# Last pair's features woven into the scan's first pair, whose loads have a home of their own; B and K side by side and turned together; a ring of 21 slots

## The chip, the cores and the metric

One Trainium2 chip, eight of its cores, one program. Each core computes 64 of the 512 latent positions (and, redundantly, what it needs of the rest) in fp32. The metric is the device time of the slowest core, in microseconds (us). The profile and the trace are of one execution, of its slowest core (core 6).

## What is computed

One block of a diffusion generator: an adaLN-modulated input projection split among chunked gMLP (A), bidirectional RWKV-7 (B) and neighbourhood attention (C), then an output projection, a squared-ReLU MLP, and two residual LayerNorms. The part that the change touches is B:

```python
def wkv_scan(r, w, k, v, a, b, s0):
    def step(s, inp):
        r_t, w_t, k_t, v_t, a_t, b_t = inp
        sa = jnp.einsum('dbhvk,dbhk->dbhv', s, a_t)
        s = s * w_t[..., None, :] + sa[..., :, None] * b_t[..., None, :] + v_t[..., :, None] * k_t[..., None, :]
        return s, jnp.einsum('dbhvk,dbhk->dbhv', s, r_t)
...
    y_c, s_ctx = bidir_wkv(*pc[:6], s0)
    y_l, _ = bidir_wkv(*pl[:6], s_ctx)
...
        mix_l = jnp.matmul(jnp.concatenate([ya_l, yb_l, yc_l], axis=-1), w_out[l])
        xl = layer_norm(ALPHA * xl + g1 * mix_l, ln1_g[l], ln1_b[l])
        xl = layer_norm(ALPHA * xl + g2 * sq_relu_mlp(xl * (1.0 + sc2) + sh2, w_up[l], w_down[l]),
                        ln2_g[l], ln2_b[l])
```

## The kernel before

Every engine has one instruction stream written out by hand, and each waits for the others by semaphores. The 12 heads of B are 6 pairs (128 partitions each). Sequences are cut into chunks of T = 64 positions; a core has 12 forward and 5 backward chunks, 17 "instances". The stages that matter here, in order of time:

- **Features of a pair** (`for j in range(BPAIRS)`, PE L1158 on, ScalarE L1521 on, VectorE L1914 on). TensorE multiplies the pair's two input tiles (L874 to L876) between small products: `rates` (L1049), `norms` (L1059), `norms_spread` (L1068), the bonus (L1176), and the strictly triangular products `lt` and `lw` (`blocks`, L1076). VectorE convolves, sums the decays (L1873), and scales the vectors (L1947 to L1952, signal `scaled`). ScalarE stores them to DRAM: A, B, K and the lower blocks in `hatd`, receptances in `readd`, values, bonus and gates in `valued`. In the last pair (j = 5) there is no next tile, so TensorE has no other work there.
- **Solve.** SP writes the 32x32 diagonal blocks of `lt`/`lw` to DRAM (`gather`, L648), loads them by block (`solve`, L665), GpSimd inverts them by forward substitution (L841 to L847), and SP stores the inverses (`scatter`, L656). SP's order is `gather(j)`, `scatter(j-1)`, `solve(j)`; one solve at a time.
- **Scan of a pair** (PE L1258 on). It loads the pair's vectors (`load_vectors`, L674), the lower blocks and inverses (`load_blocks`, L698, L687, L690), and the turned inverses (`load_turned_blocks`). First stage, in the order of `FIRST_STAGE`: `inv` (L1125), `vt` (values turned, L1084), `gk` (L1076, copied by VectorE L1902), `rr` (L1141), `gv`, `invT` (L1153, copied by VectorE L1911), `at`. Then `zz` and `w` by groups of instances, with B and K turned onto the other axis between them (`keys_turned`, L1093, copied by VectorE L2065, second heads by ScalarE L1624), then the transfer matrices `tr` and `nk` (L1294, L1301), and `rc` (L1309). From pair 1 on, the chain over chunks of the pair before (L1203, L1210) is interleaved, and in pairs 1 to 4 a quarter of a modulation matrix is multiplied by rows (`row_piece`, L1102), whose 1 MB pieces SP loads (L602) eight a pair.
- The first 12 products of pair 0's first stage (`EARLY`) stand in the last pair's features, between the bonus and `lt`: PE L1179, VectorE L1943. Pair 0's vectors, and all its blocks, are loaded by SP in j = 4, after the last input weight piece is used (`used1`); pair 1's in j = 5, after `gather(5)`.
- **Tail.** SP prefetches 13 of the 16 `w_out` pieces (1 MB each) in pair 5, then waits for the gate rows (`F["gates"]`, L800), which ScalarE stores after its scan loop, and only then issues the rest: 131 pieces of `w_out`, `w_up` and `w_down` in a ring of 19 slots (12 + 1, 3 freed early, 3 freed late).

## Time and profile before

| | us |
|---|---|
| median of 3 runs | 1639.09 (1585.28 to 1646.74) |
| the profiled execution, its own time | 1578.94 |
| its span, core 6 | 1577.2 (the other cores 1563.8 to 1575.3) |

| engine | busy us | share |
|---|---|---|
| PE | 1290.5 | 82% |
| DVE | 608.7 | 39% |
| ACT | 308.1 | 20% |
| POOL | 366.0 | 23% |

The page's chain of work that ended last gives PE 52% and DMA 35% of the span. In its 40 slices (39.4 us each), TensorE is busy 5 to 9 tenths in the nine from 789 to 1143 us (the last features and the scan), and DMA is 9 tenths busy from 1183 us nearly to the end. A row of the timeline has the start, the length, the engine, the line, the operation and its shape; brackets give idle time and who ended it. Clock is the granted TensorE clock as a share of full speed.

### The profile page before, as it was taken

To read this page: it belongs to the slowest core of one execution; us is meant where nothing else is said; L and a number is where in the kernel's file an instruction comes from. 1 tells how busy PE (TensorE), PEld (TensorE's weight loads), DVE (VectorE), ACT (ScalarE), POOL (GpSimd) and SP (SyncE) were. 2 spreads that over 40 slices of the span, in tenths; PEclk is the share of its full clock that TensorE was granted. 3 is DMA by queue.
4 is the path that set the end of the run, shared out by engine and by line. 5 is a ranking of instruction groups with operands and counts; after the bars stand their busy time and mean duration, and the time that the engine had idled before them with its cause. 6 is when DMAs were issued, how large, how long until landed. Compare 5 with 4: busy or idle time off the path is not lost.

```text
span 1577.2 us, 25802 instructions; the slowest of 8 cores (1563.8 to 1577.2 us)
## 1 busy us (share of the span) xinstructions
PE 1290.5 (82%) x11117; PEld 871.7 (55%) x11117; DVE 608.7 (39%) x1044; ACT 308.1 (20%) x553; POOL 366.0 (23%) x436
## 2 busy tenths in 40 slices
PE   3678898999889999999957888987868777666665
PEld 0246687999569888888856566767422111111111
DVE  0224664564763458776772344334340000000001
ACT  0123310111721233433322313332000000000000
POOL 1100233341043009687586550000000000000000
PEclk9989999999989999999967989898888888899999
DMA  9996967664841143334347786659689999999996
GB/s 299 328 329 236 290 219 231 220 221 140 280 127 59 49 130 130 86 93 144 102 131 223 236 298 212 198 190 331 61 265 347 336 347 333 336 342 341 344 341 223
DMA packets 110864, 360.67 MB, mean 229 GB/s; under 512 B 47180, under 2 KB 50776, under 8 KB 84128
## 3 DMA queue, kind: packets, MB, share of 16 engines
q1 hardware_dynamic: 89608, 300.08, 58.2%
q10 hardware_dynamic: 21144, 58.95, 12.1%
q8 instruction: 88, 1.44, 0.4%
q14 instruction: 24, 0.20, 0.1%
HBM read 336.92 MB, written 22.07 MB: 228 GB/s over the span
## 4 chain that ended last, share of the span: by engine, by line
PE 52%; DMA 35%; DVE 6%; issue 4%; ACT 1%; SPq 1%; another core or an unknown queue 1%; ACTq 0%; DVEq 0%
DMA buf<-w_up 12%; DMA buf<-w_down 11%; PE bank L874 9%; PE bank L875 9%; PE bank L876 9%; DMA buf<-ada 6%; PE bank L1076 5%; PE bank L1241 2%; PE bank L1102 2%; PE bank L1084 2%; PE bank L1093 2%; DMA gate_rows<-buf 2%; PE bank L1049 2%; PE bank L961 1%; PE bank L1052 1%
## 5 line engine op out<-in xcount | busy, mean ns | idle before, releaser
L1241 PE MATMUL bank<-buf 128*64 128x512 f32 x1152 | 306.5, 661 | 117.0 <-DMA buf<-w_down 57.5
L874 PE MATMUL bank<-buf 128*128 128x330 f32 (+1 forms) x832 | 296.1, 356 | 2.4 <-DVE buf L1707 1.7
L875 PE MATMUL bank<-buf 128*128 128x330 f32 (+1 forms) x832 | 288.9, 347 | 0.0
L876 PE MATMUL bank<-buf 128*128 128x330 f32 (+1 forms) x832 | 288.5, 347 | 0.0
L1241 PEld LDWEIGHTS bank<-buf 128*64 128x64 f32 x1152 | 76.7, 146 | 330.8 <-DMA buf<-w_down 113.5
L874 PEld LDWEIGHTS bank<-buf 128*128 128x128 f32 x832 | 160.6, 193 | 24.7 <-issue 12.6
L875 PEld LDWEIGHTS bank<-buf 128*128 128x128 f32 x832 | 160.9, 193 | 7.6
L876 PEld LDWEIGHTS bank<-buf 128*128 128x128 f32 x832 | 159.9, 192 | 9.1
L2101 DVE TENSOR_TENSOR buf<-bank,buf 128x512 f32<-128x512 f32 x4 | 2.8, 692 | 393.7 <-PE bank L1241 393.5
L823 POOL CAST buf<-buf 128x1024 fp32r<-128x1024 f32 x30 | 36.8, 1228 | 380.9 <-DMA buf<-wst 380.9
L846 POOL TENSOR_TENSOR buf<-buf 68x30 f32<-68x30 f32 (+9 forms) x180 | 120.2, 668 | 14.1
L845 POOL TENSOR_TENSOR buf<-buf 68x30 f32<-68x30 f32 (+9 forms) x180 | 115.3, 640 | 14.1
L1733 DVE TENSOR_TENSOR buf<-buf 128x1024 fp32r<-128x1024 f32 (+2 forms) x70 | 79.2, 1147 | 80.1 <-ACT buf L1390 79.4
L1721 DVE SCALAR_TENSOR_TENSOR buf<-buf 128x1024 f32<-128x1024 f32 x60 | 91.9, 1569 | 25.5 <-DMA buf<-adarows 25.4
L1383 ACT COPY buf<-bank 128x384 f32<-128x384 f32 (+3 forms) x106 | 47.6, 465 | 270.1 <-PE bank L1012 77.3
L1076 PE MATMUL bank<-buf 64*64 64x64 f32 x2328 | 88.7, 234 | 12.3 <-issue 6.2
L1076 PEld LDWEIGHTS bank<-buf 64*64 64x64 f32 x2328 | 82.3, 149 | 29.2 <-issue 22.8
L961 PE MATMUL bank<-buf 128*32 128x512 f32 x256 | 50.0, 869 | 50.5 <-DMA buf<-ada 50.4
L825 POOL TENSOR_TENSOR buf<-buf 128x1024 fp32r<-128x1024 f32 x30 | 80.6, 2687 | 2.4
L1390 ACT CAST buf<-buf 128x1024 fp32r<-128x1024 f32 (+2 forms) x70 | 66.9, 973 | 42.9 <-DMA buf<-wst 13.9
L1649 ACT ACTIVATE buf<-bank 128x512 f32<-128x512 f32 x8 | 4.8, 597 | 299.0 <-PE bank L1241 299.0
L961 PEld LDWEIGHTS bank<-buf 128*32 128x32 f32 x256 | 6.0, 127 | 83.8 <-DMA buf<-ada 72.4
(239 smaller groups left out, 1417.8 us busy)
## 6 DMA issues: line engine op xcount, KB each, us to landing
buf<-w_up SPq DMA_DIRECT2D x64, 1024.0 KB, 32.9
buf<-w_down SPq DMA_DIRECT2D x64, 1024.0 KB, 33.3
buf<-ada SPq DMA_DIRECT2D x32, 1024.0 KB, 10.1
buf<-adaquarters SPq DMA_DIRECT2D x32, 1024.0 KB, 15.8
buf<-adarows ACTq DMA_DIRECT2D x60, 512.0 KB, 6.4
buf<-wst SPq DMA_DIRECT2D x52, 512.0 KB, 5.4
buf<-w_out SPq DMA_DIRECT2D x16, 1024.0 KB, 18.5
scaled_keys<-buf ACTq DMA_DIRECT2D x24, 544.0 KB, 4.9
```

The source lines that it names most:

```text
L825: G.tensor_tensor(wl[slot], raw[slot], wh[slot].bitcast(F32), ALU.subtract).then_inc(split_p, 1)
L845: step(G.tensor_tensor(part, a[:, k + 1:, k:k + 1].to_broadcast(shape), a[:, k:k + 1, 0:k].to_broadcast(shape), ALU.mult))
L846: step(G.tensor_tensor(a[:, k + 1:, 0:k], a[:, k + 1:, 0:k], part, ALU.add))
L874: pe.matmul(dst, wh[slot][:, c], high, start=k == 0, stop=False)
L875: pe.matmul(dst, wh[slot][:, c], rest, start=False, stop=False)
L876: mm = pe.matmul(dst, wl[slot][:, c], high, start=False, stop=k == KT - 1)
L961: mm = pe.matmul(banks[ROWS_BANK + c][32 * u:32 * u + 32, :], csil32[:, k, :], ring0[b][:, 512 * u:512 * u + 512], start=part == 0, stop=p ...
L1076: mm = pe.matmul(bank[hs, T * n:T * n + T], lhs[hs, left(i)], rhs[hs, right(i)], start=True, stop=True)
L1241: mm = pe.matmul(dst[hs, :], lhs, piece[:, columns(b, h)], start=first, stop=last_one)
L1390: S_.copy(wh[slot][:, w], raw[slot][:, w]).then_inc(high_a, 1)
L1721: ins = V.scalar_tensor_tensor(part, rring[i % RINGR], csil[:, k, 0:1], part, ALU.mult, ALU.add)
L1733: V.tensor_tensor(wl[slot][:, w], raw[slot][:, w], wh[slot][:, w].bitcast(F32), ALU.subtract).then_inc(split_v, 1)
```

## The change

It does four things.

1. **The last pair's features go into pair 0's scan.** The loops over features end at pair 4; for pair 5 only convolution, sums and norms (VectorE) and rates (ScalarE, PE) stay ahead. `EARLY` is gone: the rest of pair 5's features stands at fixed places of pair 0's scan on each engine. Its banks change (6 and 7 instead of 4, 5, 6).
2. **Loads have a home of their own.** A, values, lower blocks and inverses of even pairs go to `aside`, which no first-phase buffer overlaps, so pair 0's are loaded in j = 3; its keys, receptances and turned blocks in j = 4, and there also all of pair 1's; pair 2's vectors and keys in j = 5. `load_vectors` is split into `load_vectors` and `load_keys`.
3. **B and K side by side.** T5 and HK are the two halves of each 128-wide instance of one buffer `TK`; one store and one load move both, and `keys_turned` is one `transpose` of 128x128 per instance (17 a pair) where there were two products with the identity (34).
4. **Ring of 21 slots**: 14 pieces in the ring (before 12), slot 14 in `aside`. The reserve of `dynamic_dma_scratch_size` goes from its default to 1024 bytes.

```diff
-RING2, FREED_EARLY, FREED_LATE = 12, 4, 3
+RING2, ROWS_FROM, FREED_EARLY, FREED_LATE = 14, 3, 4, 3
...
-        T0, T1, T5, HK = (f0(IW) for _ in range(4))
+        T0, T1 = (f0(IW) for _ in range(2))
+        TK = f0(2 * IW)
+        T5, HK = (TK.rearrange("p (i x t) -> p i x t", x=2, t=T)[:, :, x, :] for x in range(2))
...
+        aside = fc(2 * IW + TOK + NI * BASE)
+        AE, cVE, LTs, X = aside[:, 0:IW], aside[:, IW:IW + TOK], aside[:, IW + TOK:2 * IW + TOK], aside[:, 2 * IW + TOK:]
+        raw2.append(aside[:, 0:PIECE2])
+        vectors = ((AE, ring2[:, PIECE2:PIECE2 + 2 * IW], cVE), (AH, BKH, cV))
...
             def load_vectors(j):
-                sp.wait_ge(F["stored"], 80 * (j + 1))
+                sp.wait_ge(F["stored"], 64 * (j + 1))
+                if j > 1:
+                    there(sp, ("at", j - 2, 2))
+                ah, _, cv = vectors[j % 2]
+                sp.dma_start(ah, hatd[j, 0]).then_inc(vectors_loaded[j % 2], 16)
+                sp.dma_start(cv, valued[j, :, 0:TOK]).then_inc(vectors_loaded[j % 2], 16)
+
+            def load_keys(j):
                 if j > 1:
                     there(sp, ("bk", j - 2, 4))
-                    there(sp, ("at", j - 2, 2))
                     ready(sp, ("rr", j - 2, 0))
-                for to, n in zip(vectors[j % 2], (0, 1, 2)):
-                    sp.dma_start(to, hatd[j, n]).then_inc(vectors_loaded[j % 2], 16)
-                sp.dma_start(vectors[j % 2][3], valued[j, :, 0:TOK]).then_inc(vectors_loaded[j % 2], 16)
+                sp.dma_start(vectors[j % 2][1], bkd[j]).then_inc(keys_loaded[j % 2], 16)
...
                 gather(j)
-                if j + 2 == BPAIRS:
-
-                    sp.wait_ge(used1, N1)
-                    sp.dma_start(masks, small_masks).then_inc(R["masks"], 16)
+                if j + 3 == BPAIRS:
                     load_vectors(0)
                     load_blocks(0)
+                if j + 2 == BPAIRS:
+
+                    sp.wait_ge(used1, N1)
+                    load_keys(0)
+                    sp.dma_start(masks, small_masks).then_inc(R["masks"], 16)
                     load_turned_blocks(0)
-                if j + 1 == BPAIRS:
                     load_vectors(1)
+                    load_keys(1)
                     load_blocks(1)
                     load_late(0)
                     load_turned_blocks(1)
-                    sp.wait_ge(F["stored"], 16 * 5 * BPAIRS)
+                if j + 1 == BPAIRS:
+                    load_vectors(2)
+                    load_keys(2)
+                    sp.wait_ge(F["stored"], 16 * 4 * BPAIRS)
...
-                    for n in range(RING2 - 1):
+                    for n in range(ROWS_FROM + RINGW):
                         piece2(n)
                     features_stored(sp)
-                    for n in range(RING2 - 1, RING2 + 1):
+                    for n in range(ROWS_FROM + RINGW, RING2):
                         piece2(n)
...
                 for n, i in enumerate(instances_turned(f)):
-                    for hs, src in zip(heads, vectors[j % 2][1:3]):
-                        mm = pe.matmul(bank[hs, P * n:P * n + P], src[:, inst(i)], ident, start=True, stop=True)
+                    mm = pe.transpose(bank[:, P * n:P * n + P], vectors[j % 2][1][:, P * i:P * i + P], ident)
...
+            last = BPAIRS - 1
+            pe.wait_ge(F["bias"], last + 1)
+            rates("rw", last, TW, 0)
+            rates("ra", last, TA, 1)
             for j in range(BPAIRS):
                 rows = 8 * j - 8 if 1 <= j <= ROWS_WHOLE // 8 else None
                 for n, ((name, g), _) in enumerate(FIRST_STAGE):
-                    if j or n >= EARLY:
-                        first_product(j, name, g)
+                    first_product(j, name, g)
+                    if j == 0 and (name, g) == ("vt", 1):
+                        pe.wait_ge(F["squares"], last + 1)
+                        norms(last)
+                    if j == 0 and (name, g) == ("gk", 2):
+                        norms_spread(last)
+                    if j == 0 and (name, g) == ("gv", 2):
+                        bonus_and_gate(last)
...
                     if g == 0:
+                        if j == 0:
+                            lower_blocks(last, 0, 1)
...
+                    if j == 0 and g < 2:
+                        lower_blocks(last, g + 1, g + 2)
+                if j == 0:
+                    upper_blocks(last)
```

On ScalarE, of pair 5, `store_scaled` (three DMAs, before four) stands in pair 0's scan between the copies of groups 1 and 2 of `zz` and `w`, `store_late` after group 2, and `store_lower` after the second heads' copy.

What this does to the order on TensorE, from the last pair's norms on. Before, norms (L1059) and their spreading (L1068) and the bonus (L1176, L1177) come first, then `inv` (L1125), `vt` (L1084), `gk` (L1076), `rr` (L1141), `gv` together with `lt` and `lw` (L1076), `invT` (L1153), `at` (L1084):

```order
L1059 MATMUL bank<-buf 128x2 x6
L1068 MATMUL bank<-buf 64x128 x12
L1176 MATMUL bank<-buf 128x64
L1177 MATMUL bank<-buf 128x64
L1125 MATMUL bank<-buf 64x32 x34
L1084 MATMUL bank<-buf 64x64 x24
L1076 MATMUL bank<-buf 64x64 x34
L1141 MATMUL bank<-buf 64x64 x8
L1076 MATMUL bank<-buf 64x64 x92
L1153 MATMUL bank<-buf 32x32 x34
L1084 MATMUL bank<-buf 64x64 x34
```

In the changed kernel `inv` is L1164, `vt` and `at` L1115, norms L1082, spreading L1093, `gk`, `gv` and `zz` L1107, `rr` L1180, the bonus L1099 and L1100, `invT` L1192:

```order
L1164 MATMUL bank<-buf 64x32 x34
L1115 MATMUL bank<-buf 64x64 x24
L1082 MATMUL bank<-buf 128x2 x6
L1107 MATMUL bank<-buf 64x64 x34
L1093 MATMUL bank<-buf 64x128 x12
L1180 MATMUL bank<-buf 64x64 x8
L1107 MATMUL bank<-buf 64x64 x34
L1099 MATMUL bank<-buf 128x64
L1100 MATMUL bank<-buf 128x64
L1192 MATMUL bank<-buf 32x32 x34
L1115 MATMUL bank<-buf 64x64 x34
L1107 MATMUL bank<-buf 64x64 x24
```

`inv` and `vt` moved ahead of the norms, `gk` ahead of the spreading; `lt` and `lw` (58 of the 92 rows of L1076) are gone from here and stand behind the turning of B and K.

VectorE in the same place. Before, the bonus (L1929 to L1931), the clearing of XT (L1936), the normed keys (L1939), the copies of `gk` and `rr` (L1902, L1905), the scaling (L1947 on):

```order
L1929 TENSOR_TENSOR buf<-buf 128x768
L1929 TENSOR_TENSOR buf<-buf 128x320
L1930 TENSOR_TENSOR buf<-buf 128x64
L1931 SCALAR_TENSOR_TENSOR buf<-buf 128x64
L1936 MEMSET buf 128x1088
L1939 SCALAR_TENSOR_TENSOR buf<-buf,bank 128x384 x2
L1902 TENSOR_TENSOR buf<-bank,buf 128x384 x2
L1902 TENSOR_TENSOR buf<-bank,buf 128x320
L1905 TENSOR_TENSOR buf<-bank,buf 128x256
L1947 SCALAR_TENSOR_TENSOR buf<-buf 128x768
```

Changed, clearing is L2068, the copies L1970 and L1973, normed keys L2004, scaling L2008 and L2012 on, the bonus L1997 to L1999:

```order
L2068 MEMSET buf 128x1088
L1970 TENSOR_TENSOR buf<-bank,buf 128x384 x2
L1970 TENSOR_TENSOR buf<-bank,buf 128x320
L2004 SCALAR_TENSOR_TENSOR buf<-buf,bank 128x384 x2
L2008 SCALAR_TENSOR_TENSOR buf<-buf 128x12x64
L2008 SCALAR_TENSOR_TENSOR buf<-buf 128x5x64
L1997 TENSOR_TENSOR buf<-buf 128x12x64
L1997 TENSOR_TENSOR buf<-buf 128x5x64
L1998 TENSOR_TENSOR buf<-buf 128x64
L1999 SCALAR_TENSOR_TENSOR buf<-buf 128x64
L1973 TENSOR_TENSOR buf<-bank,buf 128x256
L2012 SCALAR_TENSOR_TENSOR buf<-buf 128x768
```

The copies of `gk` moved ahead of the normed keys and the bonus; the instructions are the same ones.

## Rows read from the trace of the kernel before

**Rows 1.** Timeline of PE, last pair's features to pair 1: start us, us, what [idle before].
```profile
797.37 2.83 PE L1068 MATMUL bank<-buf 128*64 128x128 f32 x24 [9.09 <-DVE buf L1927]
...
821.07 5.62 PE L1076 MATMUL bank<-buf 64*64 64x64 f32 x116 [6.10 <-DVE buf L1952]
...
829.75 0.52 PE L1076 MATMUL bank<-buf 64*64 64x64 f32 x12
...
842.44 1.42 PE L1294 MATMUL bank<-buf 64*64 64x64 f32 x24 [2.28 <-ACT buf L1624]
...
856.37 2.77 PE L1125 MATMUL bank<-buf 32*64 32x32 f32 x48 [7.17 <-DMA buf<-inverse_blocks]
...
868.17 1.06 PE L1102 MATMUL bank<-buf 128*32 128x512 f32 x8
```

**Rows 2.** Timeline of PE: starts of pair 2 and pair 5, and pair 5's last product.
```profile
911.25 1.59 PE L1125 MATMUL bank<-buf 32*64 32x32 f32 x48
...
1068.88 1.59 PE L1125 MATMUL bank<-buf 32*64 32x32 f32 x48
...
1118.15 0.45 PE L1309 MATMUL bank<-buf 64*64 64x64 f32 x8
```

**Rows 3.** Timeline of SP, DMA issues from pair 5's features to pair 3.
```profile
789.61 1.38 SPq L674 DMA_DIRECT2D buf<-scaled_keys  x3
...
801.55 0.30 SPq L687 DMA_DIRECT2D buf<-turned_inverse_blocks  x1
...
830.49 0.32 SPq L656 DMA_DIRECT2D inverse_blocks<-buf  x1
...
848.27 0.37 SPq L698 DMA_DIRECT2D buf<-scaled_keys  x1
...
857.19 5.19 SPq L602 DMA_DIRECT2D buf<-adaquarters  x8
...
889.37 0.50 SPq L698 DMA_DIRECT2D buf<-scaled_keys  x1
...
934.06 0.34 SPq L698 DMA_DIRECT2D buf<-scaled_keys  x1
```

**Rows 4.** VectorE in two stretches: length, busy (instructions), TensorE's clock, DMA share, GB/s.
```profile
797.20:821.00 23.80, 14.52 (x20) 0.64 0.23 54
821.00:829.40 8.40, 6.44 (x23) 0.73 0.71 274
```

**Rows 5.** Timeline of PE: six turned blocks of 128x128 of one attention pair.
```profile
352.70 0.87 PE L1005 MATMUL bank<-buf 128*128 128x128 f32 x6
```

**Rows 6.** Groups by line in 830:856: B and K of pair 0 turned.
```profile
L1093 PE MATMUL bank<-buf 128*64 128x128 f32 x68 | 4.4, 277 | 0.0
```

**Rows 7.** Timeline of ScalarE's queue: three stores of pair 5.
```profile
823.17 2.48 ACTq L1570 DMA_DIRECT2D scaled_keys<-buf  x3
```

**Rows 8.** Three solves: length, busy of PE PEld DVE ACT POOL, clock, DMA, GB/s.
```profile
652.90:705.60 52.70, 52.34 (x387) 44.88 (x386) 40.75 (x61) 19.42 (x32) 47.91 (x62) 1.00 0.28 93
785.30:830.50 45.20, 27.89 (x578) 26.04 (x576) 32.30 (x60) 13.85 (x29) 40.40 (x62) 0.66 0.47 139
840.80:877.90 37.10, 26.69 (x524) 21.66 (x526) 13.66 (x34) 4.36 (x9) 32.33 (x62) 0.77 0.87 281
```

**Rows 9.** Timeline of SP in the tail: weight pieces and gate rows.
```profile
1062.77 14.94 SPq L757 DMA_DIRECT2D buf<-w_out  x13
...
1148.16 2.58 SPq L790 DMA_DIRECT2D buf<-gate_rows  x4
...
1258.38 24.03 SPq L754 DMA_DIRECT2D buf<-w_up  x8
```

**Rows 10.** Chain of waits, 1100:1165: start us, us, what.
```profile
1123.10 24.98 DMA gate_rows<-buf
```

**Rows 11.** PE in two stretches: length, busy (instructions), granted clock, DMA share, GB/s.
```profile
780.00:800.00 20.00, 10.91 (x58) 0.70 0.64 180
857.00:911.00 54.00, 47.02 (x905) 0.85 0.83 264
```

286 lines of the change are left out of this document (167 added, 119 removed).

## The prediction

> **What bounds the kernel now.** I read the tail first, then the scan, then the place where features and scan meet. In the tail SP issues eight weight pieces in 24.03 us, 3.0 us for each, and this goes on to the end [rows 9]: from 1151 us the time is that of the 131 pieces not yet issued. What lets them start is the gate rows: ScalarE stores them as soon as its scan loop is over, they take from 1123.10 to 1148.08 [rows 10], and SP waits for them before anything else (its gate rows at 1148.16 [rows 9]). So whatever ends the scan earlier moves the whole tail earlier, and each further piece that is issued before this wait takes 3.0 us off the end.
>
> The scan runs pair after pair: pair 1 starts at 856.37, pair 2 at 911.25, pair 5 at 1068.88, and the last product of pair 5 ends at 1118.6 [rows 1, 2]. That is 54.9 us for pair 1 and 52.5 for each of pairs 2 to 4, with TensorE busy 47.0 of 54 us [rows 11]: within a pair, TensorE's own work is most of the path.
>
> Where features and scan meet it isn't. TensorE idles 9.09 us for the norms, 6.10 us for the scaled vectors, 2.28 us for the second heads, and 7.17 us for pair 1's inverse blocks, which SP issued only at 848.27 [rows 1, 3]. VectorE, which it waits for, is itself busy only 14.52 of 23.8 us there [rows 4]: it waits for `gk` while TensorE sits behind it in a fixed order.
>
> **Pair 0 up to `zz`.** Norms stay where they are in time: `inv` and `vt` now fill part of the 9.09 us and VectorE isn't ready for norms before. From 797.2 on VectorE has the same 14.52 us of work up to the scaled vectors [rows 4], in another order. If it never waited it would be done at 811.7; if it waited as before (9.3 us), at 821.0. I take 3 us of waits (the spreading, 2.83 us [rows 1], now stands behind `gk` on TensorE, and the keys' load stands behind `gather(4)`): 814.7. The first copy of `invT` is 0.7 us more (I take a third of the 2.15 us that all six need, an estimate from the 6.44 us busy of the second stretch [rows 4], in which they lie). `zz` starts at 815.4 where it started at 829.75 [rows 1]: 14.3 us earlier, bounds 8 and 17.
>
> **From `zz` to `tr`** there were 12.7 us (829.75 to 842.44 [rows 1]). Turning B and K took 4.4 us in 68 records [rows 6]. Six transposes of 128x128 take 0.87 us [rows 5]; less one record's length (0.28) that is 0.12 us apiece, so 17 take 2.0 us, and 2.3 with the ends of three groups. That saves 2.1 us a pair; it is worth nothing where ScalarE's copies, which run beside it, end last, so its bounds are 0 and 2.4. Against it, ScalarE now issues pair 5's stores between its copies: three such took 2.48 us, and a smaller one followed [rows 7]. I take 3 us, bounds 0 and 4. `tr` starts at 815.4 + 12.7 - 2.1 + 3 = 829.0.
>
> **From `tr` to pair 1.** `tr`, `nk` and `rc` took from 842.44 to about 849.2 (856.37 less the 7.17 idle [rows 1]), 6.8 us. The `lt` and `lw` products, 5.62 us before [rows 1], now stand between them, all but the first group (1.2), which lies under the wait for the second heads: 4.4 us. Pair 1 could start at 840.2. Its blocks no longer hold it: their loads follow pair 0's turned blocks, issued at 801.55 before [rows 3] and no later now, 25 us ahead and more. What hid behind the 7.17 us wait comes out with it; nothing else was late. So pair 1 starts 16.2 us earlier.
>
> **What is late next.** Two things don't move. GpSimd's solve of pair 3 ends at 830.5 [rows 8], SP stores it at 830.49 and can load the next only then [rows 3]; SP's new wait in front of this, pair 1's turned blocks for the last `w` of pair 0, ends near 822, so it costs nothing, but if it ended after 830.5 every microsecond would be one of the solve. `gather(5)` needs that load, and the row pieces (857.19 [rows 3]) stand behind it. Four loads (pair 2's) stand between instead of pair 1's, so I put the rows at 847, 10 us earlier for a pair that starts 16.2 earlier. The first row product came 11.8 us after the pair's start (868.17 [rows 1]) and 11.0 after the issue. How much of this 11.0 the transfer needs isn't shown: the cost is 0 to 6 us, I take 4.
>
> Pair 1 then ends at 840.2 + 54.9 - 2.1 + 4 = 897.0. But pair 2's inverse blocks stand behind `scatter(4)` and `solve(5)` on SP: the solve ends at 877.9 as before [rows 8], and the load, at 889.37 before [rows 3], is about 3 us earlier because pair 2's vectors are already there: 886.4. Pair 1's took 8.1 us from issue to use [rows 1, 3]; with the rows on the queues I take 12. Pair 2 starts at 898.4, 12.8 us earlier than at 911.25. Pair 3's come at 934.06 [rows 3] plus 12, 946; pair 2 ends at 898.4 + 52.5 - 2.1 = 948.8, so nothing waits there. Pairs 2 to 5 each save 2.1: 8.4 us. The scan ends 21.2 us earlier.
>
> **The tail.** 14 pieces instead of 13 are issued before the wait for the gate rows: 3.0 us. The other new slot is issued behind that wait, when DMA is the bound anyway: 0, and 3.0 if it were not. **At nothing:** the loads of pair 0 in j = 3 (seven issues of some 0.45 us on SP, before the next `scatter`) lie under a solve of 52.7 us [rows 8], 3 us if they don't; the strided T5 and HK lie under the tile products in pairs 0 to 4, and in pair 5 a tenth more on the 14.52 us would be 1.5; the smaller reserve concerns DMAs issued by GpSimd, and GpSimd issues none.
>
> **Sum:** 21.2 + 3.0 = 24.2 us. The span goes from 1577.2 to 1553.0, the execution's own time from 1578.94 to 1554.7; I say 1555. The median of the runs shown, 1639.09, is 60 us above this profiled execution and their fastest, 1585.28, is 6 above. The trace has one execution and doesn't say at which of these levels a later run lies; at the median's, the same saving gives 1614.9.
>
> **The rivals.**
>
> *The solves get in the way.* A solve took 52.7 us where VectorE was busy 40.75 of it, 45.2 with 32.30, and 37.1 with 13.66 [rows 8]. VectorE is busier at pair 0's end now. Were the solve of pair 4 to take 52.7 instead of 37.1, pair 2's blocks would come 15.6 us later, at 914.0, 2.8 later than before; with 8.4 and 3.0 gained, 8.6 us remain: 1570. Were pair 5's as slow, pair 3 would start at 934.06 + 31.2 + 12 = 977, 13 late, and with 6.3 and 3.0 gained it is 1583. Against it: the denser VectorE work is over by 830, before that solve begins (840). *SBUF — State Buffer* of the Trainium skill (Who interferes with whom) says that VectorE and GpSimd share one pair of ports as an exclusive lock, also for VectorE instructions with two SBUF inputs; the three solves agree with that. By that rule the moved work slows the solve of pair 3 no more than before, since it is the same work in the same solve.
>
> *More comes through.* If neither rows nor blocks hold pairs 1 and 2, the gain is 16.2 + 5 x 2.1 + 3.0 = 29.7, and 32.7 if ScalarE's stores lie beside something: 1546 to 1549. For it: each of the two holds is 4 us or less by my own count. Against it: GpSimd's solve fills the time to 877.9 [rows 8], whatever the others do.
>
> *Slower: TensorE's clock.* It was granted at 0.85 in pair 1, and at 0.70 in the stretch with the long idle [rows 11]. TensorE has about 47 us of work a pair; at 0.70 that is 47 x (0.85/0.70 - 1) = 10 us more, 50 over five pairs: 1555 + 50 = 1605, over the time before. It decides from a mean of 0.77 on, where the loss (4.8 a pair) reaches the gain. For it: the pairs are denser at the start and their products fewer. Against it: there is less idle time, not more.
>
> *It doesn't do what it says:* TensorE waits for VectorE at `zz` until 829 as before. Then 7.2 from the loads, 10.5 from turning and 3.0 remain less the stores' 3, and rows and blocks hold nothing: 1561. It lies inside the likeliest case's range.
>
> **How the numbers follow.** The likeliest (with the last one) 0.57, its own range 1546 to 1565: 9 us either way, from zz's bounds (8 to 17), the rows (0 to 6), and turning (0 to 2.4 in five pairs). Solves 0.19, more 0.19, clock 0.05. Two per cent (31.6 us; about what a measurement of this kernel can tell from no change) below 1578.94 is 1547.4: half of "more" and 0.07 of the likeliest reach it, 0.17. Slower by over 2% is 1610.5, within reach of the clock alone: 0.04. No change within 2%: 0.79. The range is 1541 to 1620: down to "more" with the full 2.4 for turning, up over the solves' 1583 and to the median's level, 1614.9, and 5 us beyond.
>
> **What would show it.** `zz` of pair 0 at 815, `tr` at 829, pair 1 at 840 with no idle for inverse blocks before it; turning 2.3 us a pair; the first row product of pair 1 behind an idle of some 4 us; pair 2 at 898, idle for inverse blocks before it; the wait for the gate rows ended near 1127; 14 pieces before it. I am wrong if VectorE still waits 9 us in 797 to 821, if a solve is longer than 45 us after 840, if pair 3 waits for its blocks, or if pairs 2 to 5 are as long as before, since ScalarE and not TensorE then ends last between `zz` and `tr`.

## The result, and the profile of the changed kernel

The changed kernel takes 1581.27 us in the median of 15 runs (lowest 1569.72), the kernel before, timed beside it, 1598.02. The ratio is 0.9900, with a 95% interval of 0.9878 to 0.9922: 16 us faster (12 to 20), which is within 2%. Forecast were 24. As a time, 1555 us were forecast, 26 less than came out, and most of that is the level and not the change: the forecast set out from the profiled execution's 1578.94 us, 19 us below the median of 1598.02, and the saving is 7 to 8 us short. The profiled execution of the changed kernel took 1582.1 us.

In it, core 3 is the slowest. The list of the cores says first that this core stands apart: before, the eight cores spanned 1563.8 to 1577.2 us, now 1537.0 to 1580.3. The mean fell by 10.2 us, the highest rose by 3.1.

```profile
core 2: 1566.0 us, clock 0.926
core 3: 1580.3 us, clock 0.914
core 4: 1562.8 us, clock 0.935
core 5: 1537.0 us, clock 0.947
```

On the page, GpSimd's solves (L868, L869) are now on the chain of work that ended last, with 12% of the span, where they had no share before:

```profile
DMA 40%; PE 36%; POOL 12%; issue 6%; DVE 4%; SPq 1%; ACT 1%; ACTq 0%; DVEq 0%; POOLq 0%
```

**Where features and scan meet.** TensorE's timeline on core 3, which answers to [rows 1, 2] (L1107 are block products, L1334 is `tr`, L1164 the start of a pair, L1141 a row piece). This core begins the last pair's rates 15.9 us later than core 6 did before, so its times are compared from there.

```profile
824.14 0.69 PE L1099 MATMUL bank<-buf 128*128 128x64 f32 x2 [4.15 <-DVE buf L1999]
...
831.26 1.61 PE L1107 MATMUL bank<-buf 64*64 64x64 f32 x48 [0.56 <-DVE buf L1979]
...
840.68 1.54 PE L1334 MATMUL bank<-buf 64*64 64x64 f32 x24 [1.55 <-ACT buf L1691]
...
850.02 1.59 PE L1164 MATMUL bank<-buf 32*64 32x32 f32 x48
...
873.76 1.94 PE L1141 MATMUL bank<-buf 128*32 128x512 f32 x8 [15.26 <-DMA buf<-adaquarters]
...
913.29 1.59 PE L1164 MATMUL bank<-buf 32*64 32x32 f32 x48
```

`zz` starts at 831.26, which is 815.3 on core 6's clock (forecast 815.4). Nothing is idle ahead of pair 1, which starts at 850.02, or 834.1 (forecast 840.2, before 856.37). Then comes the surprise: 15.26 us idle for the first row piece.

SP's timeline shows why ([rows 3] before):

```profile
844.29 0.31 SPq L667 DMA_DIRECT2D inverse_blocks<-buf  x1
...
849.76 0.25 SPq L676 DMA_DIRECT2D buf<-diagonal_blocks  x1
...
855.19 0.32 SPq L659 DMA_DIRECT2D diagonal_blocks<-buf  x1
...
861.26 5.67 SPq L613 DMA_DIRECT2D buf<-adaquarters  x8
...
896.82 0.34 SPq L713 DMA_DIRECT2D buf<-scaled_decays  x1
```

The solve of pair 3 ends just before 844.29; its blocks' store, the next solve's load, `gather(5)`, which waits until that load has landed, and pair 2's vectors and keys all stand ahead of the row pieces. These are issued at 861.26, 11.2 us after pair 1's start, where they were issued 0.8 us after it before; they need another 12.5 us. Before, the first of them landed 6.1 us after its issue (core 6) and TensorE took it 11.0 us after; now it takes 12.5 us (core 3), behind pair 2's vectors and keys, 2.1 MB in four loads. The views of the eight pieces, before and now:

```profile
DMA to landing us min/median/max: 6.1/13.9/22.4
```
```profile
DMA to landing us min/median/max: 12.5/21.1/29.1
```

On all cores the first piece landed after 5.3 to 7.8 us before and takes 8.6 to 12.5 us now.

**At the scan's end.** Further down the same timeline of TensorE, in the middle of pair 5's `tr`, a wait stands without a releaser ("issue": for nothing that the profile shows), where [rows 2] had `tr` run through to 1118.15:

```profile
1112.44 0.46 PE L1334 MATMUL bank<-buf 64*64 64x64 f32 x3 [1.38 <-issue]
1130.10 0.90 PE L1334 MATMUL bank<-buf 64*64 64x64 f32 x11 [17.20 <-issue]
```

The gate rows are stored at 1133.60 and issued by SP at 1156.58 (before 1148.16 [rows 9]). Cores 0, 4 and 6 have such waits too, of 4.7, 17.5 and 8.8 us; before, no core had one of over 4.5 us in pair 5, or of over 3 us in this place.

**All cores, stage by stage.** Means over the eight cores of one profiled execution each, in us, from the starts in TensorE's and SP's timelines. Runs in which one die was disturbed are left out of all means over runs, here and below. The last pair's rates start where column 2 begins; up to there the changed kernel took 783.4 us and the kernel before 780.8, and the other runs lie between 778 and 786, so this difference isn't told from scatter. "Changed again" is the changed kernel on the chip and in the job of the last experiments.

| | rates to pair 1 | pair 1 | pairs 2 to 4 | pair 5 to first `w_out` product | to SP's gate rows | to the end |
|---|---|---|---|---|---|---|
| before | 78.3 | 50.9 | 154.3 | 51.0 | 23.5 | 431.9 |
| changed | 54.5 | 62.9 | 146.0 | 57.2 | 23.2 | 433.4 |
| changed again | 55.3 | 61.9 | 146.2 | 55.7 | 18.9 | 429.8 |

Three questions come out of it: what the row pieces cost, what holds TensorE in pair 5, and whether the transposes and the fourteenth piece bring what was forecast.

### The profile page after: what moved, and what is told of

Read it like the earlier page. It is cut to its first block, busy times and chain, and to the rows that moved or that the text cites. A ratio compares the mean times of both kernels' runs of the same rounds, so it can differ in the third digit from the quotient of the medians.

```text
span 1580.3 us, 25180 instructions; the slowest of 8 cores (1537.0 to 1580.3 us)
## 1 busy us (share of the span) xinstructions
PE 1270.7 (80%) x10811; PEld 870.5 (55%) x10811; DVE 609.7 (39%) x1044; ACT 307.4 (19%) x553; POOL 362.1 (23%) x436
## 3 DMA queue, kind: packets, MB, share of 16 engines
q8 instruction: 86, 1.41, 0.4%
## 4 chain that ended last, share of the span: by engine, by line
DMA 40%; PE 36%; POOL 12%; issue 6%; DVE 4%; SPq 1%; ACT 1%; ACTq 0%; DVEq 0%; POOLq 0%
DMA buf<-w_up 12%; DMA buf<-w_down 12%; DMA buf<-ada 6%; PE bank L897 6%; PE bank L898 6%; POOL buf L869 6%; PE bank L899 6%; POOL buf L868 5%; PE bank L1107 3%; DMA buf<-diagonal_blocks 2%; PE bank L1141 2%; DMA gate_rows<-buf 1%; PE bank L984 1%; PE bank L1115 1%; DMA buf<-adarows 1%
## 5 line engine op out<-in xcount | busy, mean ns | idle before, releaser
L1269 PE MATMUL bank<-buf 128*64 128x512 f32 x1152 | 285.2, 621 | 131.3 <-DMA buf<-w_down 66.1
L897 PE MATMUL bank<-buf 128*128 128x330 f32 (+1 forms) x832 | 300.4, 361 | 4.1 <-DVE buf L1775 2.6
L898 PE MATMUL bank<-buf 128*128 128x330 f32 (+1 forms) x832 | 293.6, 353 | 0.0
L899 PE MATMUL bank<-buf 128*128 128x330 f32 (+1 forms) x832 | 292.9, 352 | 0.0
L1269 PEld LDWEIGHTS bank<-buf 128*64 128x64 f32 x1152 | 73.4, 140 | 328.0 <-DMA buf<-w_down 118.0
L897 PEld LDWEIGHTS bank<-buf 128*128 128x128 f32 x832 | 165.4, 199 | 26.1 <-issue 12.6
L899 PEld LDWEIGHTS bank<-buf 128*128 128x128 f32 x832 | 165.2, 199 | 8.3
L898 PEld LDWEIGHTS bank<-buf 128*128 128x128 f32 x832 | 165.9, 199 | 7.0
L869 POOL TENSOR_TENSOR buf<-buf 68x30 f32<-68x30 f32 (+9 forms) x180 | 121.6, 675 | 14.1
L868 POOL TENSOR_TENSOR buf<-buf 68x30 f32<-68x30 f32 (+9 forms) x180 | 112.3, 624 | 14.1
L1107 PEld LDWEIGHTS bank<-buf 64*64 64x64 f32 x2328 | 81.0, 146 | 23.0 <-issue 22.0
L1107 PE MATMUL bank<-buf 64*64 64x64 f32 x2328 | 88.2, 232 | 5.3 <-issue 4.7
```

Source lines behind the costliest of these rows:

```text
L868: step(G.tensor_tensor(part, a[:, k + 1:, k:k + 1].to_broadcast(shape), a[:, k:k + 1, 0:k].to_broadcast(shape), ALU.mult))
L869: step(G.tensor_tensor(a[:, k + 1:, 0:k], a[:, k + 1:, 0:k], part, ALU.add))
L897: pe.matmul(dst, wh[slot][:, c], high, start=k == 0, stop=False)
L898: pe.matmul(dst, wh[slot][:, c], rest, start=False, stop=False)
L899: mm = pe.matmul(dst, wl[slot][:, c], high, start=False, stop=k == KT - 1)
L1107: mm = pe.matmul(bank[hs, T * n:T * n + T], lhs[hs, left(i)], rhs[hs, right(i)], start=True, stop=True)
```

## The experiments

All are the changed kernel with the edit shown, except where another is named; ratios are to the kernel before on the same chip. They ran in three jobs, each on a chip of its own: the two products, the late row pieces, the small loads behind the gate rows and the piece less in the first; the runs on rows first, loads back, small loads behind pair 4 and gates early in the second; the last four in the third.

### B and K turned by two products again

```diff
-                    mm = pe.transpose(bank[:, P * n:P * n + P], vectors[j % 2][1][:, P * i:P * i + P], ident)
+                    for x, hs in enumerate(heads):
+                        mm = pe.matmul(bank[hs, P * n:P * n + P], vectors[j % 2][1][:, of_pair(x)(i)], ident, start=True, stop=True)
```

> The changed kernel with B and K turned by two products per block again (68 and not 34 instructions per half pair), all else kept. Theory A (TensorE's own work ends last between zz and tr): pairs 2 to 5, 52.3, 50.3, 49.0 us in the changed kernel's profile, are 2.1 us longer each, and pair 0 and 1 too, so the ratio to before rises from 0.990 to about 0.997 (12 us of 1598). Theory B (ScalarE's copies end last, so the transposes bring nothing): pair lengths and ratio as in the changed kernel, 0.990. In either case TensorE executes 204 more instructions before the scan's end, so the places at which it waits for nothing the trace shows (issue) move: if the 17 us waits of pair 5 depend on where its instructions are fetched, they are elsewhere or gone.

Ratio 0.9921 (0.9889 to 0.9953). The groups by line over pair 0's turning on core 3, first of the changed kernel, then of this one:

```profile
L1132 PE MATMUL bank<-buf 128*128 128x128 f32 x17 | 2.6, 286 | 0.1
```
```profile
L1133 PE MATMUL bank<-buf 128*64 128x128 f32 x68 | 4.4, 277 | 0.0
```

The turning itself is 1.8 us dearer, as in [rows 6]. In pairs 2 to 4 TensorE works on it for 13.4 us on the mean of the cores, against 8.0 in the mean of the eight profiles that have the transposes with these pairs untouched: 1.8 us a pair. But the three pairs take 149.1 us together, against 146.7 (143.1 to 148.7): 0.8 us a pair, not 2.1, and that from one profile, where those eight scatter by 2 us. The turning products alone over pairs 2 to 4 on core 3, first of the changed kernel, then of this one (length, busy and instructions of PE and PEld, granted clock, DMA share, GB/s):

```profile
913.30:1064.90 151.60, 7.54 (x51) 5.40 (x51) 0.84 0.72 234
```
```profile
897.70:1049.90 152.20, 13.12 (x204) 10.95 (x204) 0.93 0.74 241
```

Neither theory's mechanism holds. TensorE's saving doesn't come through whole, against A. But it isn't waited for at ScalarE's copy of the second heads either, against B: ahead of `tr` in pair 0, core 3 waits 1.44 us for the copy here and 1.55 us in the changed kernel (the row at 840.68), and in pairs 2 to 4 it is 1.3 and 1.6 us on the mean. What is larger with the transposes is the idle time without a releaser (10.7 us in pairs 2 to 4, 8.0 here) and the time of the other products (120.7 and 119.7 us), and the granted clock over these pairs is lower, 0.87 to 0.89 against 0.92. Why is open. The run's time can't decide it: over the mean of the cores and the runs it is 17.6 us below the kernel before on its chip, where "changed again" is 20.4 below, but pair 5 gets shorter here (51.9 us) because its waits moved. From pair 5's `zz` on, one core has a wait without a releaser of over 4.7 us (9.39, core 6); the changed kernel has four.

### Pair 1's first four row pieces later

```diff
-                    if rows is not None and n in ROW_AFTER:
+                    if rows is not None and j > 1 and n in ROW_AFTER:
                         row_piece(rows + ROW_AFTER.index(n))
+                    if j == 1 and n == ROWS_TURNED_AFTER:
+                        for i in range(4):
+                            row_piece(rows + i)
```

> The changed kernel with the first four row pieces of pair 1 taken after the last of the first products and not after four of them in between; nothing else moved. Theory A (the row pieces, issued 11 us after pair 1's start, are the new wait: 11 to 19 us idle on every core): the idle falls to some 4 us, pair 1 is shorter by 11 us, then pair 2 waits for its inverse blocks, which stand behind the solve of pair 4 (issued at 896.8, 12 us to land), so pair 2 starts 4 to 8 us earlier: ratio 0.986 to 0.987. Theory B (the blocks of pair 2 or the work behind them end last anyway): pair 1's idle goes to an idle of the same length before pair 2, ratio 0.990.

Ratio 0.9895 (0.9860 to 0.9930). The longest idle for a row piece, pairs 1 and 2 taken together, is 2.0 to 10.2 us (mean 5.4, was 14.9), and pair 1 takes 58.6 us instead of 61.9 and 62.9. So the idle is real, but 9.5 us less of it is worth 3 to 4: on core 3 the next three pieces each bring an idle of their own (1.90, 1.32 and 1.39 us), as they land one by one. Nearer to A in kind, to B in size; the ratio cannot tell.

### Pair 1's row pieces issued earlier as well

```diff
+        lowd2 = [internal("diagonal_blocks_" + n, (BLOCKS, BASE * BASE)) for n in ("even", "odd")]
...
-                if j:
-                    sp.wait_ge(F["blocks"], 16 * j)
+                if j > 1:
+                    sp.wait_ge(F["blocks"], 16 * (j - 1))
...
                 if j + 1 == BPAIRS:
-                    load_vectors(2)
-                    load_keys(2)
...
                     for i in range(8):
                         whole_row(sp, i)
+                    load_vectors(2)
+                    load_keys(2)
```

> The changed kernel with three edits to pair 1's row pieces: diagonal_blocks is two buffers in turn, so that gather(5) no longer waits for the landing of solve(4)'s load; the row pieces are issued ahead of pair 2's vectors and keys; and the first four are taken after the last of the first products, as in the run on that alone. Theory A (SP's order behind the solve of pair 3 makes the row pieces late, and pair 2's blocks, behind the solve of pair 4, are the next bound): rows issued 4 to 6 us earlier against the last pair's rates, idle for them under 3 us on the mean of the cores (14.9 in the changed kernel, 5.4 with the late place alone), pair 2 starts 6 to 7 us earlier than in the changed kernel and waits 0 to 3 us for its inverse blocks; ratio 0.985 to 0.987. Theory B (what TensorE has left in pair 1 fills the time): pair 2 starts 3 us earlier, as with the late place alone, 0.989.

Ratio 0.9885 (0.9839 to 0.9931). In pair 1 no core is idle for a row piece now, and in pair 2 it is 0.5 to 3.8 us. The first piece lands 4.9 to 6.2 us after its issue, where it took 8.6 to 12.5 behind pair 2's vectors and keys. What took the idle's place stands in TensorE's timeline at the start of pair 2 (core 3):

```profile
903.69 2.77 PE L1165 MATMUL bank<-buf 32*64 32x32 f32 x48 [12.14 <-DMA buf<-inverse_blocks]
```

and on every core (3.6 to 12.1 us). From pair 1's start to pair 2's it is 58.0 us, 0.6 less than in the run before: theory A's mechanism, B's time. Pair 2's blocks hang on GpSimd's solve of pair 4, whatever the row pieces do. So the row pieces hold TensorE for 15 us, of which at most 5 can be had.

### Pair 1's loads where they were before

```diff
                     load_turned_blocks(0)
+                if j + 1 == BPAIRS:
                     load_vectors(1)
                     load_keys(1)
                     load_blocks(1)
                     load_late(0)
                     load_turned_blocks(1)
-                if j + 1 == BPAIRS:
```

> The changed kernel with the loads of pair 1 (vectors, keys, blocks, turned blocks) issued behind gather(5), where the kernel before had them, and not behind pair 0's. Theory A (the woven features and the early loads belong together: gather(5) now needs products of pair 0, so loads behind it come at 859 on the profile's core and not at 838): pair 1 starts 16 to 20 us later than in the changed kernel (63 to 67 us after pair 0's start instead of 47) with an idle for the inverse blocks, its rows are issued 6 to 8 us later, and pair 1 itself is 10 us shorter as its row pieces are no longer late: ratio 0.994 to 0.998, most of the change's gain gone. Theory B (the loads' place matters little, since the row pieces are late anyway): pair 2 starts as in the changed kernel, 0.990.

Ratio 0.9980 (0.9953 to 1.0008). Rates to pair 1 take 75.6 us (54.5 and 55.3 in the changed kernel), with an idle on every core of 17.5 to 24.2 us; core 3:

```profile
863.95 2.77 PE L1164 MATMUL bank<-buf 32*64 32x32 f32 x48 [24.22 <-DMA buf<-inverse_blocks]
```

Pair 1 takes 53.6 us. Theory A: weaving alone gives nearly nothing, because `gather(5)` moved behind pair 0's products and takes with it all that stands behind it on SP.

### One weight piece less ahead of the gate rows

```diff
-                    for n in range(ROWS_FROM + RINGW, RING2):
+                    for n in range(ROWS_FROM + RINGW, RING2 - 1):
...
-            for n in range(RING2, N2):
+            for n in range(RING2 - 1, N2):
```

> The changed kernel with 13 and not 14 weight pieces issued before the wait for the gate rows. Theory A (the tail is bound by each core's own DMA, 3.0 us a piece): 3.0 us slower than the changed kernel, ratio 0.992. Theory B (a core that comes early moves its pieces more slowly, as in the changed kernel's profile, where the time from the gate rows' issue to the end is 444 us on the earliest and 424 on the latest core): no more than 1 us, ratio 0.990. Theory C (the 14th piece still lands when pair 5 is at work and holds up TensorE's instructions): faster than the changed kernel, 0.985.

Ratio 0.9917 (0.9891 to 0.9944). From the gate rows to the end it is 432.5 us on the mean of the cores; the five other profiles of the three jobs with 14 pieces and the small loads and the store where they were have 428.5 to 430.8 (changed again 429.8). Some 3 us for a piece: theory A, though the changed kernel's first profile, on another chip, had 433.4, and the ratio's interval holds that of the changed kernel (0.9900), so only the stage says it. TensorE's waits in pair 5 are there with 13 pieces as well (13.2, 6.3 and 12.0 us on cores 1, 5 and 6), so C is out.

### The small loads moved: behind the gate rows, and behind pair 4's variance

Two runs. The tokens' and normalisation rows' loads (`xtok`, `lnrows`) stood here:

```diff
-            sp.dma_start(xr, xtok).then_inc(E["x"], 16)
-            over_halves(lng, lnrows[0], E["rows"])
-            over_halves(lnb, lnrows[1], E["rows"])
             there(sp, ("zz", last, 2))
...
             gate_row(grow2, 1, E["gate2"])
+            sp.dma_start(xr, xtok).then_inc(E["x"], 16)
+            over_halves(lng, lnrows[0], E["rows"])
+            over_halves(lnb, lnrows[1], E["rows"])
```

> The changed kernel with the loads of the tokens (512 KB) and of the normalisation's rows (four of 256 KB to 64 partitions each) issued behind the gate rows and not at the end of pair 5. Theory A (TensorE's waits of 4 to 17 us without a releaser in pair 5, on cores 0, 3, 4 and 6 of the changed kernel's profile, come from these loads, which keep the DMA engines 0.7 to 0.9 busy at 26 to 44 GB/s just then): these waits are at most 4 us on all cores, the slowest core is 5 us above the mean of the cores and not 12 to 20, ratio 0.982 to 0.985. Theory B (they come from the weight pieces that land before): they stay, ratio 0.990 or, as these loads now stand before the last pieces, 0.992.

Ratio 0.9899 (0.9867 to 0.9930). No wait without a releaser of over 4.7 us is left in pair 5, which takes 50.1 us to the first `w_out` product (57.2 and 55.7): 6 us. They come back from the gate rows to the end: 439.8 us, 10 more than 429.8. That the small loads alone cause the waits isn't shown by this one profile: on core 4 of the changed kernel the 17.53 us ended at 1101.03, and its small loads were issued at 1103.38. There the last weight pieces were landing, at 39 GB/s between 1080 and 1090 us. The other run keeps the loads ahead of the gate rows:

```diff
+            ready(sp, ("var", last - 1))
             sp.dma_start(xr, xtok).then_inc(E["x"], 16)
```

> The changed kernel with the small loads (tokens, normalisation rows) issued once pair 4's variance is copied, when TensorE's last products that the gate rows' store waits for are over, and ahead of the gate rows as before. Theory A (these loads hold TensorE's instructions in tr of pair 5, 4 to 18 us on some 3 cores in 8, and in the run with them behind the gate rows they only cost their own time in the tail, 7 to 10 us): no wait without releaser of over 4.7 us between zz of pair 5 and the store of the gate rows; from the last pair's rates to the gate rows' issue 4 to 7 us less on the mean of the cores than the 338 to 343 of the changed kernel; the tail after it as long as in the changed kernel (429 to 433 us on the mean); the slowest core 9 and not 13 us above the mean; ratio 0.984 to 0.987. Theory B (the small loads now lie beside the gate rows' own store and slow it by as much): gate rows no earlier, 0.990.

Ratio 0.9886 (0.9847 to 0.9925). From `zz` of pair 5 on the waits are gone here too (49.2 us to the product), but the gate rows now come 30.6 us after the first product, not 19 to 23: theory B. The small loads and the gate rows' store slow each other. That pointed at the store. (Times of a core are counted from its own first instruction; that they can be set side by side between cores is taken for granted here.) In the changed kernel's profile, core 2, the neighbour of core 3, stores its gate rows just ahead of core 3's wait (ScalarE's timeline of core 2):

```profile
1100.45 1.76 ACTq L1700 DMA_DIRECT2D gate_rows<-buf  x2
```

and its DMA queues in the 27 us from 1099 us on (packets, MB, share of 16 engines) hold 4128 packets with 0.02 MB in them, two stores of 2048 elements of 4 bytes each:

```profile
q10 hardware_dynamic: 4128, 0.02, 17.7%
```

Meanwhile core 3's DMA share is 0.88 at 43 GB/s and then 0.73 at 105, against 1.00 at 326 while the weight pieces land (length, busy and instructions of PE, PEld, DVE, ACT and POOL, granted clock, share, GB/s):

```profile
1080.00:1090.00 10.00, 5.93 (x157) 5.69 (x154) 4.17 (x10) 1.42 (x4) 0.00 (x0) 0.66 1.00 326
...
1110.00:1120.00 10.00, 1.52 (x27) 1.20 (x24) 1.12 (x2) 0.00 (x0) 0.00 (x0) 0.67 0.88 43
1120.00:1130.00 10.00, 0.00 (x0) 0.00 (x0) 0.00 (x0) 0.00 (x0) 0.00 (x0) 0.50 0.73 105
```

### The gate rows stored at the start of pair 5

```diff
+                if j == last:
+                    ready(act, ("ms", 2), ("mt", ROWS_WHOLE // 4 - 1))
+                    store_gate(0)
+                    store_gate(1)
                 for n, ((name, g), reader) in enumerate(FIRST_STAGE):
```

> The changed kernel with ScalarE's two stores of the gate rows issued at the start of pair 5, when their values are ready, and not after its scan loop; SP's order is kept. Theory A (in the tail, all hangs on the gate rows' landing, 17 to 28 us after the store): SP issues the gate rows and the pieces behind them as soon as pair 5's products free the slots, 20 to 30 us earlier; the last pieces' landing moves by what of it isn't given back to DMA queues, 15 to 25 us: ratio 0.975 to 0.981. Theory B (the stores' packets, that keep the DMA engines over 1.0 busy at 1 to 4 GB/s for some 10 us, now lie among the 14 weight pieces and in front of TensorE's instructions): waits without releaser of 10 us and more in pair 5 on most cores, ratio 0.988 to 0.995.

Ratio 0.9842 (0.9804 to 0.9879), between the two theories. The gate rows no longer wait for the scan (SP issues them 13.1 us ahead of the first `w_out` product), but pair 5 takes 79.0 us to that product: the store was moved, not made cheaper, and now all cores have waits of 3 to 11 us in pair 5.

### The gate values turned first and stored as rows of 512 bytes

```diff
+                    if j == last and n == ROW_AFTER[3]:
+                        ready(pe, ("ms", 2), ("mt", ROWS_WHOLE // 4 - 1))
+                        bank = fill(("gt",))
+                        for c in range(2):
+                            mm = pe.matmul(bank[0:KT, P * c:P * c + P], modv[:, 2 + 3 * c, :, 0], ident, start=True, stop=True)
+                        mm.then_inc(full(("gt",)), 1)
...
+                        take(("gt",), row_turning[0:KT, 0:2 * P], lambda bank: bank[0:KT, 0:2 * P])
...
-                act.dma_start(gates[c].rearrange("k p -> p k"), modv[:, 2 + 3 * c, :, 0], allow_slow_non_contiguous=True).then_inc(F["gates"], 16)
+                act.dma_start(gates[c], row_turning[0:KT, P * c:P * c + P]).then_inc(F["gates"], 16)
```

Three runs belong together: the changed kernel once more, the changed kernel with this edit, and the kernel before with this edit.

> The changed kernel as it is, once more, so that the runs beside it have it on the same chip. Expected: ratio 0.988 to 0.991; the mean of the cores 18 to 20 us below the kernel before and the slowest core 15 to 17; on 2 to 4 of the 8 cores a wait without a releaser of over 4.7 us from zz of pair 5 to the gate rows' store, each on the core whose neighbour (0 and 1, 2 and 3, 4 and 5, 6 and 7) stores its gate rows at that time.

> The changed kernel with the gate values turned on TensorE (two products in pair 5) and stored as 32 rows of 512 bytes, from where they stood, in place of 4096 elements of 4 bytes; all else kept. Theory A (the stores of 4-byte elements, 17 to 28 us from issue to landing, hold up the same core's gate rows and the neighbour's small loads and TensorE's instructions): store to gate rows 3 to 6 us instead of 20 to 23; no wait without a releaser of over 4.7 us in tr of pair 5 on any core; small loads land in 5.5 to 8 us on all cores; gate rows issued 18 to 24 us earlier on the mean; ratio 0.975 to 0.979. Theory B (the waits come from where TensorE's instructions are fetched, whatever the neighbour does): they stay on 2 to 4 cores, ratio 0.980.

> The kernel before with its gate values turned and stored as rows of 512 bytes, and nothing else. Theory A (in the kernel before, the neighbour's store meets a core's small loads but no wait of TensorE comes of it, so only the core's own 20 to 23 us from store to gate rows shrink to 3 to 6): 16 to 18 us faster than before, ratio 0.988 to 0.990; the changed kernel with this store is then 21 to 25 us faster than this one, more than the 16 that it gains with the old store, and near the 24 forecast. Theory B (the store costs both kernels alike): the difference of the two with the new store is 16 us, as with the old.

| | ratio | interval | mean of the cores, over the runs | pair 5 to `w_out` | to gate rows | to the end |
|---|---|---|---|---|---|---|
| before | 1 | | 1572.7 | 51.0 | 23.5 | 431.9 |
| before, turned store | 0.9857 | 0.9789 to 0.9925 | 1542.6 | 49.4 | 1.2 | 425.9 |
| changed again | 0.9889 | 0.9845 to 0.9933 | 1552.3 | 55.7 | 18.9 | 429.8 |
| changed, turned store | 0.9696 | 0.9637 to 0.9755 | 1516.7 | 49.2 | 1.6 | 420.5 |

The stages of the first row are those of the result's section, from another chip; the other rows are from this job.

"Changed again" has its waits on cores 0, 2, 5 and 7, of 12.7, 12.2, 15.4 and 11.8 us: one in each pair of neighbours, and each time the later one. In the two profiles of the changed kernel all seven waits of over 8 us end 5.0 to 7.4 us after the neighbour issued its gate rows. Core 5's, first row, ends at 1107.27; its neighbour, core 4, had stored at 1081.33 and issued its gate rows at 1100.88:

```profile
1107.27 0.90 PE L1334 MATMUL bank<-buf 64*64 64x64 f32 x11 [15.40 <-issue]
```
```profile
1081.33 1.65 ACTq L1700 DMA_DIRECT2D gate_rows<-buf  x2
```
```profile
1100.88 3.76 SPq L813 DMA_DIRECT2D buf<-gate_rows  x4
```

With the store turned, the same stage on core 5, ScalarE's row and SP's (2.3 us later):

```profile
1113.55 1.15 ACTq L1710 DMA_DIRECT2D gate_rows<-buf  x2
```
```profile
1115.83 2.53 SPq L815 DMA_DIRECT2D buf<-gate_rows  x4
```

From issue to landing, core 3 of the changed kernel and core 5 of this one:

```profile
DMA to landing us min/median/max: 14.2/18.4/22.5
```
```profile
DMA to landing us min/median/max: 1.8/1.9/1.9
```

No core has a wait without a releaser of over 4.7 us in pair 5 now. That is theory A with more behind it than was expected of it (0.975 to 0.979). The kernel before gains more from the turned store than its theory A said (16 to 18 us): 30.1 us on the mean of the cores. Of its stages, the gate rows come 22.3 us sooner after pair 5, the tail is 6.0 us shorter, and pairs 2 to 4, which the edit leaves as they were, differ by 4.2 us: that much is scatter between profiles. The pair of kernels says what became of the forecast gain: with the old store the change is worth 20.4 us on the mean of the cores, with the turned one 25.9 (0.9696 against 0.9857). By the scatter of the runs these two are good to some 2 and 3 us, so their difference is not clear of noise; what is clear is pair 5, where no core has a long wait any more.

### All of it together

The turned values are stored at once in pair 5, and pair 1's row pieces are as in the run on rows first and late.

```diff
                         take(("gt",), row_turning[0:KT, 0:2 * P], lambda bank: bank[0:KT, 0:2 * P])
+                        ready(act, ("gt",))
+                        for c in range(2):
+                            act.dma_start(gates[c], row_turning[0:KT, P * c:P * c + P]).then_inc(F["gates"], 16)
```

> The run before with three more edits: the two stores issued in pair 5 as soon as the gate values are turned, and pair 1's row pieces as in the run on rows first and late (two buffers for the diagonal blocks, rows ahead of pair 2's vectors, the first four taken after the last first product). Theory A: the gate rows no longer hang on the scan's end, only on pair 5's w; pieces 15 on are issued as pair 5's products free their slots, another 5 to 10 us earlier than with the turned store alone, and pair 2 starts 3 to 5 us earlier: ratio 0.966 to 0.972. Theory B (the DMA queue is full with the 14 pieces until the scan's end, so nothing behind them can be earlier): 0.974 to 0.977.

Ratio 0.9629 (0.9578 to 0.9680), median 1520.72 us beside 1587.91: the fastest of all, 3.7% below the kernel before. The intervals of this and of the turned store alone overlap a little. SP issues the gate rows 303.3 us after the last pair's rates, 8 us earlier than with the turned store alone, and 6 of them are lost again until the end (426.3 instead of 420.5 us). That is theory A, with a little more than its 0.966 to 0.972.

## Why the forecast was wrong in size

Its terms beside the stages, on the mean of the cores (they were worked out on core 6, whose pair 1 took 54.9 us before where the mean is 50.9). The third column is the difference of the two kernels with the turned store, where no store gets in the way:

| stage | forecast | changed less before | with the turned store |
|---|---|---|---|
| rates to pair 1 | -16.2 | -23.8 | -23.9 |
| pair 1 | +3.3 | +12.0 | +11.3 |
| pairs 2 to 4 | -6.3 | -8.3 | -7.0 |
| pair 5 | -2.1 | +6.2 | -0.2 |
| to the gate rows | 0 | -0.3 | +0.4 |
| to the end | -3.0 | +1.5 | -5.4 |
| sum | -24.3 | -12.7 | -24.8 |

That the last column adds up to the forecast is luck: its rows are off by -7.7, +8.0, -0.7, +1.9, +0.4 and -2.4 us, and these cancel.

- **`zz` at 815.4:** hit, 815.3 on the profiled core. TensorE's largest idle there fell from 9.09 us to 4.15.
- **ScalarE's stores +3, `tr` at 829.0:** 824.8. The stores cost nothing that can be seen; from `zz` to `tr` it is 9.4 us, not 13.6. That is 4 of the 6 us by which pair 1 started earlier than forecast; the other 2 lie between `tr` and pair 1 (9.3 us, forecast 11.2). The blocks' wait went, as said.
- **Row pieces, "the cost is 0 to 6 us, I take 4":** this step failed: 11.4 to 18.6 us of idle. SP's order was read rightly (issue at 847, measured 845.3 on that clock). What it had wrong is when TensorE wants the piece and how long the piece takes. The pair started 6.1 us earlier than forecast and was ready for its first row product 8.5 us after its start (873.76 less the idle of 15.26) instead of 11.8, so it wanted the piece 9.4 us earlier, at 842.6 and not 852.0. And the piece took 12.5 us from its issue, not the 9 that go with an idle of 4: the 11.0 us read before were landing for 6.1 us and slack for the rest, which the view of landings would have told, but now four loads of 2.1 MB stand ahead of it, and without them it is 4.9 to 6.2 us again (the run with the rows first). In absolute time the first row product was near (857.8, forecast 856.0): what failed is the saving, since a pair that starts earlier only waits longer for the same landing.
- **Pair 2 at 898.4, behind its blocks:** 897.4, with no idle for blocks, since the row pieces had already held pair 1 that long. The run with early rows shows the blocks' bound right behind. Two errors met in one right number.
- **Turning -2.1 a pair:** on TensorE 1.8 to 1.9 us a pair went. What comes through is open: 0.8 us a pair by the run with two products, and by the two comparisons on one chip pairs 2 to 4 got 8.3 and 7.0 us shorter, 5.7 of them turning in both, with no more idle time. The bound that the text set, ScalarE's copies ending last, is not what took the difference (see the run).
- **The scan's end: this step failed too, by being absent.** Pair 5 was given -2.1 and got +6.2. [rows 10] was read as a fixed 25 us between two events, and not as a load on DMA queues that the neighbour uses. The trace of the kernel before had a sign of it: the small loads landed in 3.4 to 7.1 us on the other cores where a landing is seen, and in 14.7 to 27.0 us on cores 2 and 4, whose neighbours had stored first. SP's gate rows came at 1140.7 on core 6's clock (forecast 1127), and against the forecast -21.2 they came 14.2 us earlier on the mean, and as the wait hits one core of a pair, the slowest core got less than the mean: over the runs of the last job, the mean gained 20.4 us and the slowest core 17.8.
- **The piece, 3.0 us:** 2.9 us by the run with one less, against five other profiles. The tail as a whole doesn't show it: it is 1.5 us longer, 2.1 shorter (changed again) or 5.4 shorter (turned store) than before.
- **Its signal and rivals:** "a solve is longer than 45 us after 840" did not come true (pair 4's took 37.0, and pair 3's 45.2 as before), nor did the clock as a rival: 0.84 in pair 1 on core 3 (0.85 before), and 0.88 in pairs 2 to 4 on the mean of the cores (0.90 before), far above the 0.77 from which it would decide. "More comes through" held for pair 1's start alone.

Weaving and loads are one edit: the loads back in their old place cost 0.8 to 0.9% of the 1.0 to 1.1%.

## What to carry to other kernels

When a stage moves earlier, list everything queued behind its waits on the queue that moved with it, and ask two things of its transfers: when each landed (here 6.1 us after its issue, although it was used after 11.0), and what will stand ahead of it on the queue (which made it 12.5). Look at the packets of a store, not only at its bytes: 16 KB in 4096 elements cost more than a 1 MB piece, and turning the values first, by two products in pair 5, took it away: 2% on the changed kernel, where the change itself had brought 1%. With cores that share memory, read the neighbour's queues too, and judge by the mean of the cores as well as by the slowest.

## What the runs showed of the hardware

- **A store of 4-byte elements is felt by the neighbouring core.** Two stores of 8 KB each took 14.2 and 22.5 us to land on core 3, and small loads (512 and 4 x 256 KB) landed in 16 to 26 us on those later cores of a pair whose loads met the neighbour's store (3 and 6; in "changed again" 0, 5 and 7), instead of 4.5 to 8.2 on the cores that met none (two more, 0 and 4, lie between). As rows of 512 bytes, at the store's old place, the stores land in 1.4 to 2.5 us, and the small loads in 3.5 to 8.3 us on every core. This was not expected.
- **TensorE waits beside such traffic, for nothing that the profile names.** The long waits in pair 5 stood at one of two instructions, whatever the core (11 products left of a group of L1334, or 14 of one of L1107), and such points lie about 126 products, that is 252 instructions with their weight loads, apart (counted in the kernel before, core 6: 20 + 68 + 38 products from 1089.63 to 1096.20, 10 + 16 + 24 + 48 + 28 from there to 1104.65 us). The page's row of the instruction queue says 1.41 MB in 86 packets, 16 KB each. *Runtime: NRT & Kernel Launch* of the Trainium skill (Instruction fetch mechanics) says that an engine's instructions are refilled over a DMA queue in blocks of 16 KiB, 256 instructions, and that crossing one is mostly hidden. The trace agrees with the size. Hidden it is only in part: idle time without a releaser adds up to 10.4 us in pairs 2 to 4, before as in the changed kernel, in pieces of 0.3 to 4.5 us that lie, on the cores counted, 122 to 127 products apart or a multiple of it, and the one point that met the neighbour's store cost 17.2 us. That the waits are for this refill is an inference. That the long ones go with the store of 4-byte elements is shown by three profiles without it (none over 4.7 us in pair 5 on 24 cores, against one to four cores of eight in each of the seven profiles of changed kernels that have the store and the small loads where they were); that they need the small loads is not.
- **Two neighbours share the tail.** Over the eleven profiles with the old store, a core whose gate rows are issued 1 us later ends 0.7 us later, and its neighbour 0.3 us later (a fit with a level of its own for each profile; it leaves 2.2 us). In the changed kernel with the turned store, core 2 moved 386 GB/s while core 3, at the scan's end, moved 94 (1090 to 1100 us); with both in the tail they had 347 and 346 (1150 to 1160 us; rows below, core 2's and then core 3's). *HBM Reference* of the Trainium skill (Specifications) says that two cores share one stack's bandwidth, 358 GB/s for each when both stream and about 425 alone; the trace agrees in kind, with lower numbers.

```profile
1090.00:1100.00 10.00, 10.00 (x56) 3.00 (x52) 3.42 (x12) 0.00 (x0) 0.00 (x0) 1.00 1.03 386
...
1150.00:1160.00 10.00, 10.00 (x50) 3.35 (x48) 0.00 (x0) 0.26 (x1) 0.00 (x0) 1.00 0.97 347
```
```profile
1090.00:1100.00 10.00, 8.82 (x116) 4.79 (x112) 5.29 (x17) 0.32 (x1) 0.00 (x0) 1.00 0.39 94
...
1150.00:1160.00 10.00, 9.31 (x46) 3.34 (x44) 0.00 (x0) 1.19 (x2) 0.00 (x0) 1.00 1.00 346
```
